# Expert weight loads issued from two engines in place of one

**Profile.** How to read it: one execution, slowest core, us unless ns; L and a number is a source line. 1 busy time by engine, 2 the same in 40 slices (tenths; PEclk the granted TensorE clock), 3 DMA queues, 4 the chain that set the end, 5 groups by cost and what they waited for, 6 DMA issues and landing times.

```text
span 2423.8 us, 27658 instructions
## 1 busy us (share of the span) xinstructions
PE 2294.2 (95%) x10722; PEld 1776.4 (73%) x10722; DVE 1942.4 (80%) x1333; ACT 1362.0 (56%) x868; POOL 312.1 (13%) x185
## 2 busy tenths in 40 slices
PE   7898899999999919999999999999999999999997
PEld 2334778876757818888888888888888888888885
DVE  4766799838775478889888888888898898898887
ACT  2113432242433127767767777777777677677775
POOL 0443400000000000202102102102012022021011
PEclk9889999999999959999999999999999999999998
DMA  7567344548562249899999999999999999999997
GB/s 267 216 240 284 109 131 128 140 148 308 210 216 87 89 181 378 322 388 392 358 399 379 363 406 366 370 410 356 371 410 356 370 411 357 388 391 358 400 378 295
DMA packets 201521, 734.81 MB, mean 303 GB/s; under 512 B 15202, under 2 KB 61186, under 8 KB 181429
## 3 DMA queue, kind: packets, MB, share of 16 engines
q1 hardware_dynamic: 193054, 702.42, 74.8%
q0 software_dynamic: 5328, 21.50, 3.1%
q10 hardware_dynamic: 3080, 10.09, 1.2%
HBM read 686.79 MB, written 47.17 MB: 303 GB/s over the span
## 4 chain that ended last, share of the span: by engine, by line
PE 62%; DVE 0%; DMA 0%; issue 0%; POOL 0%; DVEq 0%; POOLq 0%
PE psum L2271 20%; PE psum L2257 10%; PE psum L2259 10%; PE psum L2258 10%; PE psum L2242 4%; PE psum L2243 4%; PE psum L2244 4%; PE psum L2227 2%; PE psum L2216 1%; DVE arena L2371 0%; DVE w_low L2357 0%; DMA out<-arena 0%; DVE arena L2418 0%; DVE arena L2414 0%; DVE x_low L2361 0%
## 5 line engine op out<-in xcount | busy, mean ns | idle before, releaser
L2357 DVE TENSOR_TENSOR w_low<-w_raw,w_high 128x4096 fp32r<-128x4096 f32 (+2 forms) x288 | 1164.7, 4065 | 74.3 <-ACT w_high L2292 67.9
L2292 ACT ACTIVATE w_high<-w_raw 128x4096 fp32r<-128x4096 f32 (+2 forms) x286 | 958.3, 3354 | 396.9 <-PE psum L2271 177.2
L2257 PE MATMUL psum<-w_high,x_high 128*128 128x512 f32 x1024 | 403.8, 394 | 0.0
L2259 PE MATMUL psum<-w_high,x_low 128*128 128x512 f32 x1024 | 399.2, 390 | 0.0
L2258 PE MATMUL psum<-w_low,x_high 128*128 128x512 f32 x1024 | 398.6, 389 | 0.0
L2257 PEld LDWEIGHTS psum<-w_high,x_high 128*128 128x128 f32 x1024 | 192.6, 188 | 43.7 <-DVE w_low L2357 5.3
L2259 PEld LDWEIGHTS psum<-w_high,x_low 128*128 128x128 f32 x1024 | 192.2, 188 | 40.9
L2258 PEld LDWEIGHTS psum<-w_low,x_high 128*128 128x128 f32 x1024 | 192.4, 188 | 38.7
L2271 PE MATMUL psum<-w_high,a_high 128*128 128x512 f32 x704 | 219.8, 393 | 0.0
L2271 PE MATMUL psum<-w_low,a_high 128*128 128x512 f32 x704 | 217.2, 390 | 0.0
L2271 PE MATMUL psum<-w_high,a_low 128*128 128x512 f32 x704 | 217.0, 389 | 0.0
(11 more groups left out here) (365 smaller groups left out, 3152.5 us busy)
## 6 DMA issues: line engine op xcount, KB each, us to landing
w_raw<-in_ex_w_down SPq DMA_DIRECT2D x80, 2048.0 KB, 14.4
w_raw<-in_ex_w_gate SPq DMA_DIRECT2D x64, 2048.0 KB, 14.2
w_raw<-in_ex_w_up SPq DMA_DIRECT2D x64, 2048.0 KB, 14.8
w_raw<-in_ex_w_gate SPq DMA_DIRECT2D x64, 768.0 KB, 4.4
w_raw<-in_ex_w_up SPq DMA_DIRECT2D x64, 768.0 KB, 5.8
arena<-in_mod_w SPq DMA_DIRECT2D x24, 1024.0 KB, 6.5
w_raw<-in_ex_w_down SPq DMA_DIRECT2D x16, 1024.0 KB, 9.4
scratch_spec<-arena SPq DMA_DIRECT2D x8, 1024.0 KB, 11.8
```

The source lines that it names most:

```text
L2257: nc.tensor.matmul(o, xt_h[:, x], h[:, f], start=kk == 0, stop=False)
L2259: last = nc.tensor.matmul(o, xt_l[:, x], h[:, f], start=False, stop=kk == KD - 1)
L2292: nc.scalar.activation(high[n % NHI][:, 0:w], raw[n % NS][:, 0:w], ACT.Copy).then_inc(hi_done, 1)
L2357: nc.vector.tensor_tensor(low[n % NS][:, 0:w], raw[n % NS][:, 0:w], high[n % NHI][:, 0:w].bitcast(F32), ALU.subtract).then_inc(lo_done, 1)
```

**Timings so far.**

| what | value |
|---|---|
| time, median of 3 runs | 2423.97 us (2422.48 to 2427.66) |
| profiled execution | 2425.53 us, its span 2423.8 us |
| TensorE matmul busy | 2294.2 us (95%) |
| VectorE busy | 1942.4 us (80%) |
| ScalarE busy | 1362.0 us (56%) |
| hardware queue of the sync engine (q1) | 702.42 MB, 74.8% of 16 engines |
| HBM read over the span | 686.79 MB |

**Task.**

```python
def expert_choice_ffn(h, router_w, w_gate, w_up, w_down):
    n, dm = h.shape[1], h.shape[2]              # 1024 tokens, 1024 wide
    cap = CAPACITY_FACTOR * n // N_EXPERTS      # 128 tokens for each of 16 experts
    aff = jax.nn.softmax(jnp.einsum('bnd,de->bne', h, router_w).astype(jnp.float32), axis=-1)
    gates, idx = lax.top_k(jnp.swapaxes(aff, 1, 2), cap)
    xg = jax.vmap(lambda hb, ib: hb[ib])(h, idx)

    def expert(args):
        xe, wg, wu, wd = args                   # wg, wu: 1024x2816, wd: 2816x1024, all f32
        return (jax.nn.silu(xe @ wg) * (xe @ wu)) @ wd

    ye = lax.map(expert, (jnp.swapaxes(xg, 0, 1), w_gate, w_up, w_down))
    ye = jnp.swapaxes(ye, 0, 1) * gates[..., None].astype(h.dtype)
    return jax.vmap(lambda ib, yb: jnp.zeros((n, dm), yb.dtype).at[ib.reshape(-1)].add(yb.reshape(-1, dm)))(idx, ye)
```

**Patch.** The sync engine issues only the even units. The odd unit n+3 is issued by ScalarE, after its two waits and before the conversion of unit n (n is even there). For the last units of an expert, this is a unit of the next one. Unit 5 of expert 0, which the stage before had issued, is now issued by ScalarE in the expert stage.

```diff
@@ output_and_route, sync engine
-            for n in range(3, k.weights.NS):
+            for n in range(3, k.weights.NS - 1):
                 k.weights.load(sp, 0, n)
@@ experts, sync engine
             def loads(e, first):
-                for n in range(first, UNITS):
+                for n in range(first, UNITS, 2):
                     sp.wait_ge(used, multiplied(e, n - NS))
                     wt.load(sp, e, n)
             loads(0, NS)
@@ (the last expert)
-                wt.load(sp, LAST, n)
+                if n % 2 == 0:
+                    wt.load(sp, LAST, n)
@@ experts, ScalarE
-            def high_part(e, n):
+            def high_part(e, n, last_e):
                 act.wait_ge(got[n % NS], wt.landed(e, n))
                 act.wait_ge(used, multiplied(e, n - NHI))
+                u = n - NHI + NS
+                if u % 2 and u < UNITS:
+                    wt.load(act, e, u)
+                elif u % 2 and not last_e:
+                    wt.load(act, e + 1, u - UNITS)
                 w = elements(n)
                 nc.scalar.activation(high[n % NHI][:, 0:w], raw[n % NS][:, 0:w], ACT.Copy).then_inc(hi_done, 1)
@@
-                        high_part(e, n + 2)
+                        high_part(e, n + 2, last_e)
                     elif not last_e:
-                        high_part(e + 1, n + 2 - UNITS)
+                        high_part(e + 1, n + 2 - UNITS, last_e)
```

**Outcome.** Change in run time: +2.0%.

The changed kernel takes 2472.57 us (2471.03 to 2475.23, 4 runs) where the kernel before, timed beside it, takes 2423.22 us. The ratio is 1.0197, with a 95% interval of 1.018 to 1.0215: slower by 49 us, and above the predicted range, which ends at 2456.

A forecast was written before the change was run, and what follows sets the result against it. The prediction took TensorE, busy 90.00 of 90 us, to bound the expert stage; 0.36 us at unit 0 and 0.37 at unit 4 made 0.73 us for each of 15 experts, 11 us, giving 2435 us, range 2421 to 2456.

The forecast's parts named there:

- the way, slower: Whole kernel: chances slower 0.62, within 0.2% 0.24, faster 0.14.
- The issue time in front of ScalarE's conversions: Expert stage, units 0 and 4: issues moved to ScalarE delay conversions, together 0.73 us for each of 15 experts, 11 us.
- The size at unit 4: Conversion of unit 4: the issue of unit 7 goes in front, 0.37 us, counted whole because TensorE already waits there.
- The waiting that I had read at unit 0: Kernel before, 1380 us window: TensorE's 3.9 us of waits for low parts, put at unit 0.
- The mis-sized step: Units 0 and 4: issue time before ScalarE's conversions exposes 0.73 us per expert, 11 us over 15 experts.
- The term that was too small: Unit 0: two issues, 0.79 us together, before its conversion; less a margin of 0.43 us, about 0.36 us exposed.
- the margin between VectorE's end and TensorE's start: Unit 0: low part ends at 1656.37, TensorE loads its first weights at 1656.80, so 0.43 us of delay is hidden.
- The step that failed: Two queues share nearly full engines, so units may land later and ScalarE wait longer; only widens the range upwards.
- room in the chain: Units other than 0 and 4: the chain from buffer release to product has more room, so nothing is counted.
- mostly absorbed: Kernel before, 1380 us window: ScalarE's 51.5 us of waiting for up weights is mostly absorbed behind TensorE's waits for low parts.
- The zero that held: Unit 5 of expert 0: its request moves to the expert stage's start, priced at zero, its conversion being several units away.

**Why the prediction was wrong.**

**The main cause.** Two queues on the same transfer engines take bandwidth from the unit that is needed next and give it to units that are needed later. Before, units went through one queue in the order of need. Unit 7 of an expert shows it best: in the kernel before, on average, 5.0 MB of weights moved between its issue and its landing, and in the changed kernel 6.0 MB, with 0.5 MB of GpSimd's transfers in both. It landed 17.0 us after its issue, not 14.6, though it was issued on time. (Unit 6 landed 14.7 us after its issue, not 11.2; 0.7 MB more of weights are one part of that, and 0.3 MB of GpSimd's transfers, which before fell behind it, are the other.) The chain from there to the loss closes: ScalarE began to convert unit 7 later by 1.9 us, measured from the product that it waits for; TensorE had 0.7 us of slack behind it; TensorE's gap grew by 1.2 us. The engines themselves were no slower: in stretches without GpSimd's transfers (between the landings of units 4 and 5) they moved 410 GB/s with two queues and 412 with one.

That this is the cause is shown by two runs. With all loads in one queue again, on ScalarE, the kernel took 2442.7 us against 2472.6, although ScalarE then issued twice as many, and the gaps at units 7 and 11 were gone. With the second queue kept only from unit 9 on, where its issues delay no critical conversion, it took 2505.9 us: unit 9, in the empty queue, landed 3.1 us ahead of unit 8, issued 4.2 us before it, and TensorE stood still for the older one.

The Trainium skill, page "DMA: Bandwidth & Descriptors", section "Queues, rings and completion order", says that each DMA engine goes round the queues that have work, switching at packet boundaries; its section "Issuing engines are not separate DMA queues" says that transfers started by different engines "interleave with each other" on the same 16 engines. The traces agree: with the second queue from unit 9 on, 2.9 MB and 2.1 MB moved side by side while unit 9 was in flight.

**What was right.** TensorE set the pace before (busy 90.00 of 90 us at clock 1.00), so little could be won; the way, slower, was right. The issue time in front of ScalarE's conversions does cost at units 0 and 4, where I put it. The size at unit 4 was right too: I counted 0.37 us, and the gap there grew by 0.57 us while 0.22 us of waiting at unit 2 went away, 0.35 us net. The waiting that I had read at unit 0 in the kernel before was that at unit 2, as unit 0 had none; the sum does not use it.

**The mis-sized step.** I priced that issue time at 0.73 us per expert, 11 us. The gaps at units 0, 2 and 4 grew by 1.05 us per expert, and a copy of the same length put there alone, with one queue, took the kernel from 2421.3 to 2439.6 us; it lengthened the expert stage (from TensorE's first product to its last) by 16 us. The term that was too small is unit 0, 0.36 us where the gap grew by 0.70. I had let 0.43 us vanish in the margin between VectorE's end and TensorE's start, and that held: in the changed kernel 0.05 us of it is left. But the two issues delayed the conversion by 1.07 us, not by the 0.79 us that their rows add up to: it began 0.04 us after the product that releases it before, and 1.11 us after it in the changed kernel, 0.96 us of which lie between the first issue's start and the conversion's.

**The step that failed.** "A unit may land later because its successor moves beside it ... this widens the range upwards": I named the cause and put zero for it in the sum, and at the units other than 0 and 4 I counted on room in the chain. The trace of the kernel before could have priced both. Units 7 to 12 took 15 to 18 us from issue to landing, while a unit of 2 MB moves in 5.1 us, so about three of them stood in line at a time. If a second queue lets a successor move half of its 2 MB in front, that is 2.4 us at the 412 GB/s of that trace (an estimate made after the result); the changed kernel showed 1.0 MB and 2.3 us at unit 7. And the room for it was small: unit 7 already landed 0.7 us later than ScalarE could use it, and TensorE had 0.8 us of slack behind the low part of unit 7 and 1.3 us behind that of unit 11. In the changed kernel units 7 and 11 landed 2.6 and 2.8 us late, and 0.05 us of slack was left at both. I read ScalarE's 51.5 us of waiting as "mostly absorbed"; it was absorbed, but with no more than this to spare. This step cost 31 us by the times of the runs (2472.6 less 2442.7 with all in one queue on ScalarE gives 30, 49 less the 18 of the copy gives 31), 37 us by the length of the expert stage in the profiles (54 us longer, less 16). The prediction's upper bound left room for 21 us above its sum, not for that.

**The rival that fell.** After the result it seemed likely that ScalarE's issue, waiting for a landing too, fed the delay: units 9 and 11 were issued 2.6 us after their buffers were free. With the issue put ahead of the landing wait they were issued at once, and the kernel took 2478.8 us, no less. With late issue alone in one queue it took 2423.7 us, where the kernel before took 2421.3. A load issued earlier into a backlog only stands longer in it.

**The zero that held.** Unit 5 of the first expert, requested later than before, costs nothing that shows: it landed 7.6 us before its conversion began. The first expert took 96.7 us against 96.3, and the gap at unit 4 accounts for that.

**What to carry to other kernels.**

Look at the time from issue to landing beside the time that one transfer needs on the engines. Here the first was about three times the second, so transfers stood in line, and then the order of the line is a resource: keep loads that are needed in order in one queue, and do not let a later one start in an emptier queue. Here a second issuing engine had nothing to win, as the issues on the sync engine cost nothing; and an issue in front of an engine's compute is part of that engine's chain, however short it looks.

**What the runs showed of the hardware.**

- Two hardware queues moved no more than one: 410 GB/s against 412 between the landings of units 4 and 5, where both queues had work. Over 1020 to 2300 us it was 367 GB/s at a DMA share of 0.94 against 381 GB/s at 0.97 with one queue, which is the same weights over a longer time.
- A 2 MB unit alone in its queue, against a queue with older work, got 2.1 MB while the other got 2.9 MB and GpSimd's transfers 0.6 MB; in the changed kernel, with work in both queues, the split was 3.2 to 3.3 MB over the flight of unit 9. The emptier queue got nearly an equal part, not one by age or by length of the line. I had expected a share of that kind, but not that a unit would overtake by 3.1 us.
- With 0.52 MB of GpSimd's transfers between two landings, a 2 MB unit took 6.4 us (unit 9) or 7.5 us (unit 7) in place of 5.1, in the kernel before.
- An issue on ScalarE took 0.38 us in its row and moved the next conversion by 0.43 us; for a pair it was 0.96 us from the first issue's start to the conversion's.
- After a wait of 2.3 to 3.8 us TensorE's granted clock was 0.50 for 3.4 us in ten places of the run with the second queue from unit 9 on; after other waits as long it stayed at 1.00.
